# Hybrid encoder layer on eight cores: 24 split slots per head, gate slots in fours, wide weight slots in the last stage

## The chip, the cores and the metric

The kernel runs on the 8 cores of one Trainium2 chip, one program with different inputs on each core. The metric is the time of the slowest core in microseconds. The engines are TensorE (PE; PEld is its weight load), VectorE (DVE), ScalarE (ACT), GpSimd (POOL) and SyncE (SP), whose queue issues nearly all weight loads.

## The reference

One layer of a hybrid encoder, D = 2048, 8 heads of 128 in each branch, 512 prompt rows and 32 sample rows:

```
mod = silu(c) @ ada_w + ada_b -> (shift, scale, gate)
h   = RMSNorm(x) * (1 + scale) + shift
z   = h @ w_in            # q|k|v of A, gate A, beta, decay, q k v of B, gate B, merge gates A and B
A:  causal conv (4) + SiLU, gated delta rule in 64-frame blocks, RMSNorm per head, * silu(gate A)
B:  chunk-band softmax attention with a relative bias, * silu(gate B)
merged = sigmoid(mA) * (o_A @ w_proj_a) + sigmoid(mB) * (o_B @ w_proj_b)
y = x + gate * (merged @ w_out)
```

All weights are fp32 in HBM and are used at about full fp32 precision: an fp32r high part and an fp32r low part of both operands, three matmuls per product.

## The kernel before

Each of cores 0 to 3 owns 128 prompt rows, core 4 the sample, the others repeat core 4. A core computes k and v for up to 512 rows (it repeats the rows before its own) and the rest for its own 128.

The weights stream in slots of 256 KB (`SLOT` = 512 columns by 128 rows; a unit slot is 128 columns by 512 rows). One list, `SLOTS`, made by `weight_slots`, sets the order of everything: SP loads the slots in this order, ACT makes their high parts (`split_hi`), DVE or POOL their low parts (`split_lo`; `POOL_SHARE` of 12 go to POOL), TensorE multiplies. Landing places are a ring `raw` of 6 (`LAND`), in the last stage 10 (halves of the buffers gA and qB as well). A load waits until the low part of the slot that had its place is made. The split parts lie in rings of 6 places in the heads, 4 in the kv part, 8 in the last stage (`PART`), made up to 3, 2 or 5 slots ahead (`LEAD`, `split_ends`).

The stages, in order of the list:

- ada: 64 wide loads of 512 KB for shift and scale, multiplied in fp32 with the vector c.
- heads: for each of 8 heads 12 unit slots (k, v: 12 matmuls each; q: 8 short ones), with 20 slots of "own" blocks mixed between (3 matmuls of 512 columns each: two behind each k or v slot, one behind each q slot). Own blocks are the projections of the core's own rows: 0 and 1 gate A, 2 to 9 merge gates, 10 and 12 q of B, 11 and 13 gate B.
- own 10 and 11: 32 slots with nothing between.
- kv: 4 blocks of 16 kv slots (12 matmuls each) with fill between: own 12 and 13, then 64 gate slots, then 16 of the 32 slots of proj_a; the other 16 follow.
- proj_b (32 slots), then out (64 slots), column block after column block.

A gate slot is not split: one fp32 matmul takes the row c (32 columns, `cz`) against the landed weights, into one quarter of the partitions of bank `NAT` (quarter k % 4). After 16 slots of a column block `gate_row` copies the four partial rows, `gate_spread` sums them over all partitions with a matmul of ones, and `gate_add` adds the bias. The next column block starts when this is done.

The small steps of the recurrence and of the attention are hung between slots at "places" (`PLACE`): a kv slot or a k/v unit slot is four places, others one. `STEP` gives the places of a head's steps relative to the head's start (`GRID` = 56 places long), `BAND` those of the attention relative to the ends of the kv blocks (`K_AT`, `V_AT`). All engines walk the same list of places, each in order. In the last stage `merge` forms the merged block from a proj_b block, `merged_turn` transposes it, `merged_high` and `merged_low` split it, and `residual` ends an out block.

## Time and profile before

| | |
|---|---|
| median of 3 runs | 1091.99 us (1083.27 to 1096.28) |
| profiled execution | 1089.98 us, span of its slowest core 1088.2 us |
| spans of the cores | 1073.0 to 1088.2 us |
| TensorE busy | 969.8 us (89%), 6584 matmul instructions |
| DVE, ACT, POOL busy | 507.7, 451.8, 547.6 us |
| HBM read | 197.20 MB, 184 GB/s over the span |

The profile is one execution. A matmul's end is modelled, so two that follow each other overlap in the rows; the time between their starts is what one costs. An fp32 matmul is two instructions, one of fp32r is one.

### The profile page before, as it was taken

What the parts mean: (1) busy time and instruction counts of PE and PEld (TensorE: products, weight loads), DVE (VectorE), ACT (ScalarE), POOL (GpSimd) and SP (SyncE); (2) the same over time, 40 slices, a digit from 0 to 9 for tenths busy, and PEclk for the clock granted to TensorE, in tenths of its full rate; (3) what the DMA queues carried; (4) which work ended last, traced back from release to release, by engine and by line L of the source; (5) the groups of instructions that cost most, each with busy time, mean ns of one, the idle gap of its engine ahead of it and who ended that gap; (6) DMA issues with size and microseconds to landing.
All of it is one profiled execution on the core that took longest, in us unless ns stands there. A gap on an engine that the chain in (4) does not pass through costs nothing.

```text
span 1088.2 us, 17346 instructions; the slowest of 8 cores (1073.0 to 1088.2 us)
## 1 busy us (share of the span) xinstructions
PE 969.8 (89%) x6584; PEld 683.1 (63%) x6584; DVE 507.7 (47%) x931; ACT 451.8 (42%) x975; POOL 547.6 (50%) x513
## 2 busy tenths in 40 slices
PE   2586866999999999999999999999999997998877
PEld 0131133768787787878787866886555555777644
DVE  1012245464635455455546484346202118448866
ACT  1231123545455454545454555443312113446654
POOL 2002235675757676757676687567312128542212
PEclk9989868999999999999999999999999998999999
DMA  9899942555656555655556477567764665678996
GB/s 242 257 313 276 315 134 63 141 160 135 167 139 166 134 153 134 163 138 144 154 128 173 124 207 222 162 192 210 205 182 151 179 194 156 158 220 218 291 268 221
DMA packets 137605, 200.99 MB, mean 185 GB/s; under 512 B 11293, under 2 KB 63766, under 8 KB 136884
## 3 DMA queue, kind: packets, MB, share of 16 engines
q1 hardware_dynamic: 129024, 184.59, 59.9%
q10 hardware_dynamic: 8052, 14.66, 4.3%
q0 software_dynamic: 448, 0.65, 0.5%
q8 instruction: 52, 0.85, 0.3%
q14 instruction: 29, 0.24, 0.1%
HBM read 197.20 MB, written 2.66 MB: 184 GB/s over the span
## 4 chain that ended last, share of the span: by engine, by line
PE 64%; DMA 16%; DVE 7%; POOL 6%; issue 4%; ACT 2%; SPq 1%; ACTq 0%; POOLq 0%; DVEq 0%
PE ps L1802 26%; PE ps L1826 16%; DMA wide_raw<-in_ada_w 9%; PE ps L1546 3%; POOL wlo L527 3%; PE ps L1787 3%; PE ps L1488 3%; PE ps L1797 2%; DMA raw<-in_w_in 2%; PE ps L1821 2%; DVE wlo L527 2%; DMA raw<-in_w_out 2%; PE ps L1617 1%; DVE H L527 1%; PE ps L1604 1%
## 5 line engine op out<-in xcount | busy, mean ns | idle before, releaser
L527 POOL TENSOR_TENSOR wlo<-raw,whi 128x512 fp32r<-128x512 f32 x213 | 292.0, 1381 | 261.8 <-ACT whi L520 261.2
L1802 PE MATMUL ps<-whi,H 128*128 128x512 f32 x892 | 326.6, 414 | 20.6 <-POOL wlo L527 9.1
L520 ACT ACTIVATE whi<-raw 128x512 fp32r<-128x512 f32 x340 | 208.9, 632 | 243.9 <-DMA raw<-in_w_in 124.1
L1802 PEld LDWEIGHTS ps<-whi,H 128*128 128x128 f32 x892 | 169.0, 190 | 90.8 <-issue 24.8
L527 DVE TENSOR_TENSOR wlo<-raw,whi 128x512 fp32r<-128x512 f32 x127 | 109.6, 868 | 186.6 <-ACT whi L520 186.1
L1802 PE MATMUL ps<-wlo,H 128*128 128x512 f32 x446 | 176.1, 395 | 0.0
L1826 PE MATMUL ps<-H,whi 128*128 128x512 f32 x352 | 119.6, 422 | 0.0
L1787 PE MATMUL ps<-wide_raw,cz 128*32 128x512 f32 x256 | 72.5, 744 | 46.6 <-DMA wide_raw<-in_ada_w 45.3
L527 POOL TENSOR_TENSOR Ol<-raw,Oh 128x512 fp32r<-128x512 f32 x69 | 93.3, 1361 | 40.8 <-ACT Oh L520 40.6
L1802 PEld LDWEIGHTS ps<-wlo,H 128*128 128x128 f32 x446 | 85.1, 191 | 12.2 <-issue 0.5
L1456 POOL TENSOR_TENSOR H<-xT,H 128x512 fp32r<-128x512 f32 x16 | 23.2, 1468 | 123.4 <-ACT H L819 123.4
L520 ACT ACTIVATE Oh<-raw 128x512 fp32r<-128x512 f32 x96 | 59.1, 634 | 33.8 <-PE ps L1826 20.1
L1826 PE MATMUL ps<-H,wlo 128*128 128x512 f32 x176 | 71.4, 406 | 0.0
L1826 PEld LDWEIGHTS ps<-H,whi 128*128 128x128 f32 x352 | 62.9, 195 | 12.0
L1787 PEld LDWEIGHTS ps<-wide_raw,cz 128*32 128x32 f32 x256 | 10.3, 119 | 89.3 <-DMA wide_raw<-in_ada_w 79.3
L1802 PE MATMUL ps<-Oh,H 128*128 128x512 f32 x132 | 54.2, 424 | 0.4 <-POOL Ol L527 0.3
L1826 PE MATMUL ps<-H,Oh 128*128 128x512 f32 x160 | 53.6, 416 | 0.0
L1009 DVE TENSOR_TENSOR Vn<-U,ps 64x128 f32<-64x128 f32 x64 | 18.2, 285 | 55.1 <-PE ps L1604 54.9
L1797 PE MATMUL ps<-raw,cz 128*32 128x512 f32 x128 | 36.7, 604 | 4.1 <-DVE kB L1157 4.1
L1017 DVE SCALAR_TENSOR_TENSOR St<-St,glb,ps 128x128 f32<-128x128 f32 x64 | 22.1, 345 | 38.1 <-PE ps L1617 37.8
L1826 PEld LDWEIGHTS ps<-H,wlo 128*128 128x128 f32 x176 | 34.1, 194 | 7.9
L527 DVE TENSOR_TENSOR Ol<-raw,Oh 128x512 fp32r<-128x512 f32 x27 | 27.5, 1019 | 12.0 <-ACT Oh L520 11.8
(300 smaller groups left out, 1565.0 us busy)
## 6 DMA issues: line engine op xcount, KB each, us to landing
raw<-in_w_in SPq DMA_DIRECT2D x384, 256.0 KB, 3.4
wide_raw<-in_ada_w SPq DMA_DIRECT2D x64, 512.0 KB, 9.8
raw<-in_ada_w SPq DMA_DIRECT2D x64, 256.0 KB, 3.4
raw<-in_w_out SPq DMA_DIRECT2D x40, 256.0 KB, 7.4
raw<-in_w_proj_a SPq DMA_DIRECT2D x24, 256.0 KB, 4.9
raw<-in_w_proj_b SPq DMA_DIRECT2D x20, 256.0 KB, 4.9
sig<-in_x ACTq DMA_DIRECT2D x4, 1024.0 KB, 11.7
gA<-in_w_out SPq DMA_DIRECT2D x12, 256.0 KB, 7.8
```

What stands on the lines that cost most here:

```text
L520: act.activation(by_block(part(n, 0)), by_block(landing(n)), ACT.Copy).then_inc(s["hi"], 1)
L527: eng.tensor_tensor(by_block(part(n, 1)), by_block(landing(n)), by_block(part(n, 0)).bitcast(F32), ALU.subtract).then_inc(s[sem], 1)
L1009: dve.tensor_tensor(Vn[r, n % 2, :], U[r, n // 2, :], ps[r, STA, 0:P], ALU.subtract).then_inc(s["vn"], 1)
L1017: stt(S, S, glb[:, n % 2, h, t:t + 1], ps[:, STA, P:2 * P], ALU.mult, ALU.add).then_inc(s["ss_new"], 1)
L1456: pool.tensor_tensor(Hl[:, k, :], xT[:, k, :], Hh[:, k, :].bitcast(F32), ALU.subtract).then_inc(s["h_lo"], 1)
L1488: return pe.transpose(out, in_, eye[0:k, 0:k])
L1546: ins = mm(ps[o * CH:(o + 1) * CH, NAT + t // 2, at + i * CH:at + (i + 1) * CH], left[r, t, :], right(r, t), start=True, stop=True)
L1787: ins = mm(ps[32 * j:32 * j + 32, 2 * (c % 2) + half, :], cz[:, k, :], wide_raw[:, m % ADA_RING, half * SLOT:(half + 1) * SLOT], start=k = ...
L1797: mm(ps[32 * j:32 * j + 32, NAT, :], cz[:, k, :], landing(n), start=k < 4, stop=k >= KT - 4).then_inc(s["used"], 1)
L1802: ins = mm(out, x, part(n, low), start=first and m == 0, stop=final and m == 2)
L1821: mm(ps[:, ui % 2, 0:2 * Q_COLS].rearrange("p (a n) -> p a n", a=2), part(n, 0)[:, w], H[:, k, :, cols], start=k == 0, stop=k == KT - 1, s ...
L1826: ins = mm(ps[:, ui % 2, :], part(n, low)[:, w], x[:, k, :], start=k == 0 and m == 0, stop=k == KT - 1 and m == 2)
```

## The change

- Heads: 24 own slots in each head, two behind every unit slot; `GRID` becomes 60 places. Own 0 to 11 lie in the heads; own 12 and 13 follow them; the kv part has no own slots. Own 12 and 13 use banks 2 and 3 and the ring of 6 parts.
- Kv part: in each three kv slots four gate slots stand together behind the second one (16 groups); kv block 3 has two proj_a slots behind each kv slot, so only the last two proj_a slots stand behind the last kv slot.
- The gate: `cz` is 35 columns wide with c in column 3. Column block c reads columns 3-c to 35-c, so its row falls on row c of each quarter, and all 64 slots sum in one bank. One copy (`gate_rows`), then four `gate_pick` (DVE), `gate_spread` (TensorE) and `gate_add` (DVE), five places apart, from the end of kv block 3 on.
- Last stage: proj_b and out slots are loaded as wide slots, 128 rows by 1024 columns (512 KB, 4 KB a row), into five pairs of places; two column blocks advance side by side. A wide load waits for the low parts of both slots that had its pair. Banks, `merge` and `merged_turn` get places of their own. A split of the lead is not asked for when its landing place still holds an unused gate slot.

```diff
-    fill = [slot for b in range(10) for slot in block("own", b)]
+    fill = [slot for b in range(12) for slot in block("own", b)]
-        slots += mixed([("unit", h, u, c) for u in range(3) for c in range(4)], fill, [2] * 8 + [1] * 4)
-    slots += block("own", 10) + block("own", 11)
-    fill = block("own", 12) + block("own", 13)
-    for c in range(4):
-        fill += block("gate", c)
+        slots += mixed([("unit", h, u, c) for u in range(3) for c in range(4)], fill, [2] * 12)
+    slots += block("own", 12) + block("own", 13)
+    fill = [slot for c in range(4) for slot in block("gate", c)]
     for j in range(4):
         fill += block("proj_a", j, HEADS)
-    counts = [2] * 52 + [1] * 8 + [0] * 4
-    for c in range(4):
-        end = 24 + 8 * c
-        counts[end] -= 1
-        counts[end + 1] += 1
+    counts = [0, 4, 0] * 16 + [2] * 16
     slots += mixed([slot for b in range(4) for slot in block("kv", b)], fill, counts) + fill
-    for kind, count in (("proj_b", HEADS), ("out", KT)):
-        for j in range(4):
-            slots += block(kind, j, count)
-    return slots
+    for half in (0, 4):
+        for pair in (0, 2):
+            slots += [("proj_b", pair + side, k) for k in range(half, half + 4) for side in range(2)]
+    slots += [("out", side, k) for k in range(KT) for side in range(2)]
+    slots += [("out", 2 + side, k) for k in range(KT - 4) for side in range(2)]
+    return slots + [("out", 2 + side, k) for side in range(2) for k in range(KT - 4, KT)]
...
+WIDE_PLACES = (0, 2, 4, 6, 10)
+            LOAD_AFTER[-1] = [last_in(first), last_in(first + 1)]
...
-        while end < len(SLOTS) and end <= n + LEAD[PLACES[n]] and PART_BEFORE[end] < n:
+        while end < len(SLOTS) and sum(SPLIT[n + 1:end + 1]) <= LEAD[PLACES[n]] and PART_BEFORE[end] < n and (LAND_BEFORE[end] < n or SPLIT[LAND_BEFORE[end]]):
...
+        MERGE_AT, TURN_AT = [TAIL + at for at in (23, 26, 31, 34)], [TAIL + at for at in (26, 29, 34, 37)]
+        SPREAD = end_of("kv", 3) + 1
...
+                    sp.dma_start(dst, w[k * P:(k + 1) * P, SLOT * j:SLOT * (j + 2)]).then_inc(arrival(n)[0], 16)
...
+            def gate_rows():
+                dve.wait_ge(s["used"], LAST_SLOT["gate", 3] + 1)
+                dve.tensor_copy(mrow[:, :], bank(NAT)).then_inc(s["gate_row"], 1)
+            def gate_pick(c):
+                    dve.tensor_copy(pick[:, :], con[:, PICK, c:c + 1].to_broadcast([P, P])).then_inc(s["gate_pick"], 1)
...
+                mm(bank(NAT), pick[:, :], mrow[:, :], start=True, stop=True).then_inc(s["gate_ps"], 1)
...
-                if k == 0 and c:
-                    pe.wait_ge(s["gate_sb"], c)
-                mm(ps[32 * j:32 * j + 32, NAT, :], cz[:, k, :], landing(n), start=k < 4, stop=k >= KT - 4).then_inc(s["used"], 1)
+                mm(ps[32 * j:32 * j + 32, NAT, :], cz[:, k, 3 - c:35 - c], landing(n), start=c == 0 and k < 4, stop=c == 3 and k >= KT - 4,
+                   skip_group_check=True).then_inc(s["used"], 1)
```

## Rows read from the trace of the kernel before

**Rows 1.** The page's shares, first engine line: busy us, share, instructions.

```profile
PE 969.8 (89%) x6584; PEld 683.1 (63%) x6584; DVE 507.7 (47%) x931; ACT 451.8 (42%) x975; POOL 547.6 (50%) x513
```

**Rows 2.** Busy time by stage: stretch, length, busy us (instructions) per engine, clock, DMA share, GB/s.

```profile
245.00:600.00 355.00, 355.00 (x3433) 281.43 (x3435) 186.72 (x415) 178.19 (x441) 244.74 (x242) 1.00 0.55 148
632.00:672.00 40.00, 36.94 (x379) 25.78 (x378) 27.99 (x47) 24.70 (x54) 32.64 (x27) 1.00 0.79 224
673.00:743.00 70.00, 69.38 (x318) 56.67 (x319) 26.70 (x40) 30.87 (x54) 41.15 (x32) 1.00 0.63 175
744.00:820.00 76.00, 70.09 (x287) 40.99 (x286) 27.12 (x50) 18.18 (x36) 29.84 (x32) 1.00 0.71 211
820.00:901.00 81.00, 74.16 (x312) 44.03 (x312) 12.03 (x24) 14.56 (x27) 17.29 (x14) 1.00 0.57 171
901.00:971.00 70.00, 66.20 (x271) 51.03 (x272) 38.10 (x56) 26.72 (x50) 44.18 (x42) 0.95 0.58 160
...
1020.00:1084.00 64.00, 51.24 (x199) 35.95 (x197) 45.09 (x63) 37.31 (x63) 14.19 (x10) 0.97 0.91 267
```

**Rows 3.** TensorE's timeline: the first matmul of two heads' q slots.

```profile
333.90 0.39 PE L1821 MATMUL ps<-H,Oh 128*128 128x264 f32 x1
...
391.98 0.39 PE L1821 MATMUL ps<-H,whi 128*128 128x264 f32 x1
```

**Rows 4.** TensorE's timeline: first matmuls after kv block 3 (proj_a), three slots apart.

```profile
970.81 0.39 PE L1802 MATMUL ps<-whi,Oh 128*128 128x512 f32 x1
...
972.91 0.39 PE L1802 MATMUL ps<-whi,Oh 128*128 128x512 f32 x1
```

**Rows 5.** TensorE's timeline: kv slots and gate groups (L1797) in kv blocks 1 and 2.

```profile
798.90 0.50 PE L1802 MATMUL ps<-whi,H 128*128 128x512 f32 x1 [0.44 <-DVE wlo L527]
...
801.85 1.05 PE L1797 MATMUL ps<-raw,cz 128*32 128x512 f32 x4
802.83 0.50 PE L1802 MATMUL ps<-whi,H 128*128 128x512 f32 x1
...
871.70 1.06 PE L1797 MATMUL ps<-raw,cz 128*32 128x512 f32 x6
...
872.68 0.50 PE L1802 MATMUL ps<-whi,H 128*128 128x512 f32 x1
```

**Rows 6.** Gate slots: what TensorE waited for (us, times); the spread matmuls.

```profile
  DVE kB L1157: 4.1, 3
...
L1713 PE MATMUL ps<-mrow,ones x8: 590/592/592, 786.2 to 906.4; 128*128 128x512 f32 x8
```

**Rows 7.** TensorE's timeline: first matmuls of kv blocks 2 and 3.

```profile
820.07 0.47 PE L1802 MATMUL ps<-whi,H 128*128 128x512 f32 x1 [1.44 <-DVE vB L1065]
...
901.71 0.77 PE L1802 MATMUL ps<-whi,H 128*128 128x512 f32 x1 [4.15 <-DVE kB L1065]
```

**Rows 8.** Load to landing (page); high and low parts in the heads, 245 to 600 us.

```profile
raw<-in_w_in SPq DMA_DIRECT2D x384, 256.0 KB, 3.4
...
L527 POOL TENSOR_TENSOR wlo<-raw,whi 128x512 fp32r<-128x512 f32 x98 | 133.2, 1371 | 66.2 <-ACT whi L520 66.0
...
L520 ACT ACTIVATE whi<-raw 128x512 fp32r<-128x512 f32 x130 | 79.7, 635 | 49.8 <-PE ps L1826 31.7 <-DMA raw<-in_w_in 16.4 <-PE ps L1802 1.2
```

**Rows 9.** Busy time of core 0 (three rows) and core 4 (two), ada and last stage.

```profile
54.00:81.00 27.00, 23.13 (x108) 8.42 (x106) 4.83 (x14) 9.23 (x19) 0.00 (x0) 0.86 1.00 314
...
1006.00:1033.00 27.00, 23.62 (x107) 18.55 (x106) 23.85 (x34) 18.51 (x31) 7.05 (x5) 1.00 0.99 288
1033.00:1060.00 27.00, 20.59 (x73) 13.68 (x72) 16.23 (x23) 13.86 (x23) 5.25 (x4) 0.94 0.99 275
...
54.00:81.00 27.00, 21.45 (x100) 7.15 (x100) 4.91 (x14) 8.36 (x16) 0.00 (x0) 0.94 0.97 301
...
1033.00:1060.00 27.00, 22.70 (x87) 15.36 (x87) 19.46 (x28) 17.26 (x29) 6.74 (x5) 1.00 0.98 315
```

**Rows 10.** SP's queue: the first loads into the deep ring.

```profile
959.00 0.83 SPq L499 DMA_DIRECT2D gA<-in_w_proj_a  x2
```

More of the change, by code:

```diff
@@ L116, with last_in @@
 WINDOW_END = LAST_SLOT["kv", 3]
-LAND_IN = {"middle": range(RAW), "tail": (*range(RAW), 6, 7, 10, 11)}
+WIDE_PLACES = (0, 2, 4, 6, 10)
 ADA_ROUNDS = [0] * RAW + [len(range(r, len(ADA), ADA_RING)) for r in range(ADA_RING)]
-LAND, LAND_VALUE, LAND_BEFORE = [], [], []
-for at in range(len(SLOTS)):
-    ring = LAND_IN["middle" if at <= WINDOW_END else "tail"]
-    place = ring[at % len(ring)]
-    LAND_BEFORE.append(max([n for n in range(at) if LAND[n] == place], default=-1))
+LAND, LAND_SEM, LAND_VALUE, LAND_BEFORE, LOAD_AFTER = [], [], [], [], []
+SIGNALS, WIDE_SLOTS = list(ADA_ROUNDS), []
+def last_in(place):
+    return max([n for n, p in enumerate(LAND) if p == place], default=-1)
+for at, (kind, b, k, *_) in enumerate(SLOTS):
+    if kind not in ("proj_b", "out"):
+        place = first = at % RAW
+        LOAD_AFTER.append([last_in(place)])
+        SIGNALS[place] += 1
+    else:
+        wide = (kind, b // 2, k)
+        LOAD_AFTER.append(None)
+        if wide not in WIDE_SLOTS:
+            WIDE_SLOTS.append(wide)
+            first = WIDE_PLACES[(len(WIDE_SLOTS) - 1) % len(WIDE_PLACES)]
+            LOAD_AFTER[-1] = [last_in(first), last_in(first + 1)]
+            SIGNALS[first] += 1
+        first = WIDE_PLACES[WIDE_SLOTS.index(wide) % len(WIDE_PLACES)]
+        place = first + b % 2
+    LAND_BEFORE.append(last_in(place))
     LAND.append(place)
-    LAND_VALUE.append(16 * (LAND.count(place) + ADA_ROUNDS[place]))
+    LAND_SEM.append(first)
+    LAND_VALUE.append(16 * SIGNALS[first])
 SPLIT = [slot[0] != "gate" for slot in SLOTS]
@@ L135 @@
         continue
-    count = 8 if at > WINDOW_END else 6 if what == "unit" or (what == "own" and b < 12) else 4
+    count = 8 if at > WINDOW_END else 6 if what == "unit" or what == "own" else 4
     turn = sum(SPLIT[:at]) % count
@@ L480, in source @@
                     return w_in[rows_k, KV_COL[b]:KV_COL[b] + SLOT]
-                if kind == "out":
-                    return w_out[rows_k, SLOT * b:SLOT * (b + 1)]
-                if kind in ("proj_a", "proj_b"):
-                    return io[f"w_{kind}"][rows_k, SLOT * b:SLOT * (b + 1)]
+                if kind == "proj_a":
+                    return io["w_proj_a"][rows_k, SLOT * b:SLOT * (b + 1)]
                 h, u, c = slot[1:]
@@ L784, in _ @@
             steps += [(end_of("kv", 0) + 1, conv_rows), (K_AT[0] + BAND["turn_kq"] + 3 * K_STEP + 2, gate_bias)]
-            steps += [(end_of("proj_b", j) + 3, merged_high(j)) for j in range(4)]
+            steps += [(TURN_AT[j] + 1, merged_high(j)) for j in range(4)]
             steps += [(PLACE[AT["out", j, 4]], tail_load(j)) for j in range(4)] + [(end_of("out", j) + 2, tail_store(j)) for j in range(4)]
@@ L1192, in go @@
                     y = yo[:, j % 2, :]
[L1193 removed]
+                    link(dve.tensor_tensor(y, bank(OUT_BANK[j]), gate[:, SLOT * j:SLOT * (j + 1)], ALU.mult))
                     dve.tensor_tensor(y, y, xo[:, j % 2, :], ALU.add).then_inc(s["y_sb"], 1)
                 return go
[L1196 removed]
+            steps.append((end_of("gate", 3), gate_rows))
+            steps += [(SPREAD + 5 * c, gate_pick(c)) for c in range(4)] + [(SPREAD + 5 * c + 3, gate_add(c)) for c in range(4)]
             steps += [(end_of("proj_a", j), merge_a(j)) for j in range(4)]
[L1198 removed]
+            steps += [(MERGE_AT[j], merge(j)) for j in range(4)] + [(TURN_AT[j] + 1, merged_low(j)) for j in range(4)]
             steps += [(end_of("out", j) + 1, residual(j)) for j in range(4)]
@@ L1711, in go @@
                 def go():
-                    pe.wait_ge(s["gate_row"], c + 1)
-                    mm(bank(NAT), ones[:, :], mrow[:, :], start=True, stop=True).then_inc(s["gate_ps"], 1)
+                    pe.wait_ge(s["gate_pick"], c + 1)
+                    if c:
+                        pe.wait_ge(s["gate_sb"], c)
+                    else:
+                        pe.wait_ge(s["mrg_a"], 4)
+                    mm(bank(NAT), pick[:, :], mrow[:, :], start=True, stop=True).then_inc(s["gate_ps"], 1)
                 return go
-            steps += [(end_of("gate", c) + 3, gate_spread(c)) for c in range(4)]
+            steps += [(SPREAD + 5 * c + 1, gate_spread(c)) for c in range(4)]
             def merged_turn(j):
@@ L1721, in go @@
                         pe.wait_ge(s["m_lo"], j - 1)
+                    if j == 0:
+                        pe.wait_ge(s["pt"], HEADS)
+                    if j == 1:
+                        pe.wait_ge(s["gate_sb"], 4)
                     for b in range(4):
-                        ins = turn(ps[:, j % 2, b * P:(b + 1) * P], m1[:, b * P:(b + 1) * P])
+                        ins = turn(ps[:, TURN_BANK[j % 2], b * P:(b + 1) * P], m1[:, b * P:(b + 1) * P])
                     ins.then_inc(s["mT_ps"], 1)
                 return go
-            steps += [(end_of("proj_b", j) + 2, merged_turn(j)) for j in range(4)]
+            steps += [(TURN_AT[j], merged_turn(j)) for j in range(4)]
             def beta_rows():
```

94 lines of the change are left out of this document (44 added, 50 removed).

## The prediction

> **What bounds the kernel now.** I read the per-core spans first (1073.0 to 1088.2 us, clocks alike, so no core is an odd case), then the page's shares [rows 1], and then the busy time by stage [rows 2], because a share over the whole span hides that the stages have different limits. TensorE is busy 89% of the span. In the steady heads it is busy all of the time (355.0 of 355.0 us) while DMA engines are at 0.55: there only TensorE's own work counts. The four kv blocks (673 to 971 us) are nearly as full: the four windows of [rows 2] leave 0.6, 5.9, 6.8 and 3.8 us idle. The last stage is different: in the output projection (1020 to 1084 us) TensorE has 51 of 64 us, with DMA share 0.91, and 0.99 in the stretches of [rows 9]. So I cost the heads and the kv blocks as TensorE work plus named waits, and the output projection as transfer time.
>
> **Unit costs.** A slot of three matmuls with 512 columns costs 0.70 us of TensorE: three run back to back from 970.81 to 972.91 [rows 4]. A kv slot is twelve of them, 2.10 x 12/9 = 2.80. A kv slot and the pair of gate slots behind it repeat every 3.93 us (798.90 to 802.83) [rows 5], so a pair costs 1.13: 0.98 in the matmuls and the rest in the turn to 32-column work and back. The decisive row is another one: at 871.70 three gate slots (x6, two instructions each) take the same 0.98 us until the next kv matmul at 872.68. Each of the three writes another quarter of the columns, so they overlap.
>
> **Own slots into the heads.** 32 slots (blocks 10 and 11) move from behind the heads into them, and blocks 12 and 13 move out of the kv blocks into the place behind the heads. Heads: 32 x 0.70 = +22.4 us, four per head, on a period of 58.1 us (333.90 to 391.98) [rows 3]. Kv blocks: -22.4, as they were full there too. Net zero, with one wait to look at. The four extra slots of a head lie beside its q slots, where a slot is worth some 0.7 to 0.9 us of TensorE and not 1.4: now twelve such slots in a row, not eight. Behind them stand ring places: a load lands in 3.4 us (median), ACT splits it (0.635), and GpSimd takes 9 of 12 low parts at 1.37 [rows 8]. GpSimd's share is 0.75 x 1.37 = 1.03 us per slot, against about 0.94 that TensorE takes; the lead of three split slots covers the 12 x 0.09 = 1.1 us of that. So +0 to +1 us for the whole, and I take +1; the upper bound stands under the rivals.
>
> **Gate slots in fours.** 32 groups become 16. By the pair: 16 x 1.13 = -18.1 us. The fourth slot is not in the trace. From below it costs nothing (third slot: nothing), from above as much as a group by itself, 16 x 0.98 = +15.7. It is one more quarter like the third, so I stay near the lower end: +0.8. Together -17.3.
> Beside this, the Trainium skill (TensorEngine Tiling (Array Packing), Key Properties) says that changing the tiling mode drains TensorE; the trace agrees in that each gate group has about 0.15 us around its 0.98, and by that rule too it is the number of groups that is paid for.
>
> **Gate waits.** Today a gate chunk waits until the one before is spread and added: 4.1 us of TensorE in three waits [rows 6], 2.33 of it behind the load of the bias. With all chunks summed in one bank those are gone: -4.1. Four spread matmuls (2 x 0.592 pipelined, about 1.0 us) and their adds move past the kv blocks into the last stage; they cost there what they cost here, 0. They need four picks on DVE as well, but DVE loses 14 low parts from that stage at the same time.
>
> **Kv blocks otherwise.** The evacuation of a block's banks was partly covered by two fill slots behind its last kv slot (it still showed 1.44 and 4.15 us) [rows 7]. Two of three boundaries now have no fill between the blocks: +2.5, from 0 to 2.8 (twice 1.4). Feeding: four gate slots hold four of six ring places until used. The second kv slot of the next round is loaded only when the first gate slot is used. Its way is 3.4 + 0.635 + up to 1.37, about 5.5 us with the issue, and TensorE has the gate group and two kv slots, 1.1 + 5.6 = 6.7, before it needs it. Hidden when no step of ACT, DVE or GpSimd stands in between; I take +1.5 for 16 rounds, bounds 0 and 8 (0.5 us each). The attention steps are counted in places, and places go by faster now; they have some 2 us of slack: +0.5. Fourteen proj_a slots move into kv block 3, where they cost the same 0.70: zero here, and 9.8 us less TensorE work in the last stage, so again zero.
>
> **The entry to the last stage.** Today the deep ring (ten places) starts 15 us ahead: gA is filled from 959.00 [rows 10] for slots that TensorE reaches from 970.81 on [rows 4], and it finds them ready. Afterwards only two proj_a slots stand between the last kv slot and proj_b. Their split parts lie in space that the last kv slot frees, so TensorE waits for one split (0.635 and up to 1.37); then proj_b wants banks 2 and 3, whose evacuation ACT and DVE reach only behind the splits of the lead, some 4 us after the kv end, when the two slots are done at about 3. And the wide loads begin later, since each waits for the low parts of two slots. +3.5, bounds 0 and 8.
>
> **Wide slots.** Rows of 4 KB instead of 2 KB. The start of the kernel loads with 4 KB rows: core 0 gets 314 GB/s at share 1.00 (54 to 81), against 288 and 275 at 0.99 in the last stage. Core 4 speaks against it: 301 with the long rows, 315 with the short ones [rows 9]. The projection's 64 slots are 16.8 MB, of which the ring holds ten when it starts, so 54 x 0.262 MB = 14.1 MB: 50.1 us at 281.5 (the mean of core 0's two), 44.9 at 314. So -5.2 by core 0 and 0 by core 4; I take the middle, -2.5, and +1 as the upper bound (two halves must be free together).
> Trainium skill, DMA: Bandwidth & Descriptors (Where 436 GB/s comes from), holds HBM reads to about 358 GB/s per core whatever the transfer's shape; no window here reaches it. If that side is what limits, the term is 0, and the sum 2.5 us higher.
> The end: the last wide slot feeds the fourth last slot and the last one, and the four slots of column block 3 stand behind it in ACT's order. Today one slot stands behind the last landing. Four more splits of 0.635, partly beside TensorE: +2.3. The residual of block 2 is then hidden, as it was before.
>
> **Sum.** +1.0 (heads' feeding) -17.3 -4.1 +2.5 +1.5 +0.5 +3.5 -2.5 +2.3 = -12.6 us. From the profiled span of 1088.2 that is 1075.6. That execution took 1089.98 us, 2 us below the median of 1091.99; so about 1079 on the median's scale, 1.2% faster. A change under 1% can't be told from none by measuring this kernel.
>
> **Rivals.**
> *A. The heads starve (slower).* Twelve cheap slots in a row run faster than the ring and GpSimd can fill them. The stretch behind the heads is the same kind of row, 32 slots one after the other: it fills the window from 632 to 672, 1.25 us a slot, at DMA share 0.79 [rows 2], though it carries the last head's chain as well. If the twelve slots fall to that pace they take 15.0 instead of 11.3 us: +3.7 us per head, +29.6 in all (the one counted taken off), 1108. It decides from 3.1 us per head on, (10.9 for 1% + 12.6 + 1) / 8. Against it: TensorE in the heads has no idle time, and that stretch has 3.1 us only; the rest of its time is chain work. 10%.
> *B. The fourth gate slot does not overlap,* or the splits between interrupt the group: +14.9, 1094. Against it stands the triple. 7%.
> *C. The tail takes it back.* Entry at 8, wide slots at +1, kv feeding at 8: +4.5, +3.5 and +6.5, 1094 together, or half of that, 1086. Within 1% of before. 25%.
> *D. It gives more:* wide slots by core 0 (-2.7), entry hidden (-3.5), feeding free in kv and heads (-2.5), boundaries at half (-1): 1069. 20%.
> *E. It does not do what it says* (gate groups broken up by loads that come one at a time, 3 us behind each other): like B with the waits of one load, 1095. 3%.
> The forecast, 1073 to 1081, has 35%.
>
> **How the numbers follow.** Faster by over 1% (under 1081): the forecast and D, 55%. Within 1%: B, C and E, 35%. Slower: A, 10%. The range goes from D with some margin for terms that add up, 1060, to 1096, which holds B and C and leaves out A.
>
> **What the profile will show.** Heads: period 58.1 + 2.8 = 60.9 us with TensorE still without idle time; over 62 speaks for A. Gate groups: x8 at 0.98 to 1.1 us; 16 of them. TensorE's wait for the gate adds: none. Kv block 0 near 55 us instead of 69; the kv part as a whole about 265 instead of 297. At the kv end a gap of 2 to 4 us. Output projection: 60 to 62 us instead of 63.5. I would be wrong if heads or the tail show new waits of over 10 us, or if the proj_b stretch, now with four spreads, becomes a chain of DVE steps.

## The result and the profile after

The changed kernel takes 1130.58 us (median of 4 runs, 1126.81 to 1131.88) against 1090.28 us (median of 4, 1083.27 to 1096.28) for the one before: ratio 1.037, 95% interval 1.030 to 1.044, so 3.0 to 4.4% slower. The forecast was 1079, the range ended at 1096. The profiled execution has a span of 1125.0 us (1108.9 to 1125.0 over the cores) where the one before had 1088.2. All times below are read on its slowest core, core 6; those of the kernel before are of its slowest, core 0. Both cores run the same instructions, and where the choice of the core matters the mean over the eight is given.

The page's line of shares, which answers to [rows 1]. The busy time of TensorE is the same within 2 us; the 37 us are waiting and slower products, not more work.

```profile
PE 971.3 (86%) x6584; PEld 693.8 (62%) x6584; DVE 501.5 (45%) x920; ACT 446.4 (40%) x975; POOL 564.6 (50%) x524
```

Busy time by stage, columns as in [rows 2]: steady heads, the 32 slots behind them, kv blocks 0 to 3, and the last stage in two parts.

```profile
245.00:600.00 355.00, 346.16 (x3130) 271.14 (x3128) 179.75 (x384) 177.38 (x436) 253.44 (x240) 1.00 0.56 150
674.00:709.00 35.00, 31.71 (x317) 23.92 (x315) 25.13 (x41) 21.90 (x47) 27.57 (x24) 1.00 0.77 233
714.00:774.00 60.00, 58.55 (x261) 41.40 (x261) 11.55 (x24) 10.10 (x20) 13.71 (x13) 0.96 0.47 148
774.00:851.00 77.00, 63.79 (x271) 43.97 (x269) 24.87 (x46) 17.57 (x35) 29.45 (x32) 0.89 0.55 163
851.00:918.00 67.00, 60.46 (x286) 43.40 (x284) 9.50 (x19) 14.30 (x26) 18.48 (x15) 0.97 0.52 168
918.00:1005.00 87.00, 75.70 (x310) 58.46 (x310) 41.69 (x61) 34.11 (x63) 53.88 (x49) 0.94 0.58 163
1005.00:1051.00 46.00, 35.07 (x161) 26.22 (x160) 33.15 (x52) 24.98 (x47) 12.87 (x9) 0.89 0.73 208
1051.00:1125.00 74.00, 57.33 (x214) 41.70 (x212) 51.09 (x71) 37.05 (x65) 13.50 (x10) 0.91 0.80 237
```

Three things differ. The heads, full before (355.0 of 355.0), now have 8.8 us idle in 355 and fewer instructions in it. The kv windows have waits of up to 6 us. And the granted clock of TensorE, 1.00 in the first three kv windows of [rows 2] and 0.95 in the fourth, is 0.96, 0.89, 0.97 and 0.94 in them, and 0.89 to 0.91 in the last stage.

*Heads.* TensorE's timeline, the first matmul of two heads' q slots, as in [rows 3]:

```profile
406.26 0.39 PE L1859 MATMUL ps<-H,whi 128*128 128x264 f32 x1
...
469.36 0.39 PE L1859 MATMUL ps<-H,whi 128*128 128x264 f32 x1
```

A head takes 63.1 us here and 63.0 to 64.0 elsewhere, where 58.1 was measured before and 60.9 forecast. From the first to the last product of a head's four q slots it took 8.5 us with three own slots between them; it takes 13.3 to 14.5 us with six. The rest of the period is as long as it was and holds one own slot more. The heads end at 672 us and not at 633. Of the 8.8 us that TensorE is idle in the window, 3.6 wait for ScalarE's copies of the recurrence's output, 3.0 for steps of the inversion on VectorE and 1.0 for low parts of GpSimd:

```profile
PE ps L1635 <- ACT o_nat L661: 3.6, 5, 1.3
```

*Gate groups.* The timeline, as in [rows 5]: four slots (x8, two instructions each) from 757.91 to the next kv matmul at 758.90.

```profile
757.91 1.06 PE L1834 MATMUL ps<-raw,cz 128*32 128x512 f32 x8
758.90 0.50 PE L1840 MATMUL ps<-whi,H 128*128 128x512 f32 x1
```

0.99 us for four slots: the fourth one is free, like the third. Small steps that hang between the slots break three of the 16 groups into shorter ones.

*Kv.* The border from block 0 to block 1, on three engines (TensorE, ScalarE, VectorE). Such borders showed 1.44 and 4.15 us before [rows 7].

```profile
773.99 0.39 PE L1840 MATMUL ps<-whi,H 128*128 128x512 f32 x1
779.51 0.76 PE L1840 MATMUL ps<-whi,H 128*128 128x512 f32 x1 [5.13 <-DVE kB L1093]
...
771.38 0.63 ACT L548 ACTIVATE whi<-raw 128x512 fp32r<-128x512 f32 x1 [3.31 <-DMA raw<-in_w_in]
775.64 1.26 ACT L548 ACTIVATE whi<-raw 128x512 fp32r<-128x512 f32 x2 [3.63 <-DMA raw<-in_w_in]
...
776.81 1.06 ACT L706 COPY kB<-ps 128x512 f32<-128x512 f32 x2
...
776.94 1.22 DVE L555 TENSOR_TENSOR wlo<-raw,whi 128x512 fp32r<-128x512 f32 x1 [4.20 <-ACT whi L548]
778.09 1.28 DVE L1093 COPY kB<-ps 128x512 f32<-128x512 f32 x2
```

Read it backwards. TensorE waits for VectorE's part of the evacuation (L1093), which starts at 778.09. VectorE stood before a low part (L555), which waited 4.20 us for the high part. ScalarE made that at 775.64, after 3.63 us of waiting for the load; its own evacuation (L706) stood behind it too. Block 0 had been done since 774.4, after 59.9 us where it took 69 before and near 55 was forecast. The same chain gives 5.66 us at the entry to kv and 5.90 us at the border to block 3; 4.88 us before the product at 803.52 wait for the normalised k. Over the kv part, from its first to its last kv product, TensorE is busy 258.8 of 290.8 us and idle 32.0; before it was busy 280.8 of 297.4 us and idle 16.6 (stretch, length, TensorE busy, clock, DMA share, GB/s; after, then before):

```profile
714.50:1005.30 290.80, 258.80 (x1124) 0.94 0.54 162
```

```profile
673.60:971.00 297.40, 280.84 (x1191) 0.99 0.62 180
```

The borders between the blocks take 13.2 us of it (5.5 before) and low parts 6.8 (5.8 before). The steps of the attention take 11.2 us, and they took nothing before:

```profile
PE ps L1519 <- POOL kB L1421: 4.9, 1, 4.9
PE ps L1693 <- ACT qT L748: 3.2, 2, 2.9
PE ps L1715 <- ACT shared L763: 3.1, 1, 3.1
```

Where the chain starts is in the view of waits: ScalarE's for landings in kv, after (714 to 1005) and then before (674 to 971), with us in total, times, longest:

```profile
ACT whi L548 <- DMA raw<-in_w_in: 130.7, 38, 12.5
```

```profile
ACT whi L520 <- DMA raw<-in_w_in: 85.7, 24, 7.9
```

What a wait costs beyond itself is in the clock column. Four stretches of 4 us around that border:

```profile
772.00:776.00 4.00, 2.38 (x11) 1.65 (x9) 0.69 (x1) 0.36 (x2) 0.00 (x0) 1.00 0.75 267
776.00:780.00 4.00, 0.49 (x1) 0.50 (x2) 2.42 (x3) 1.86 (x4) 1.77 (x2) 0.65 0.48 172
780.00:784.00 4.00, 4.00 (x11) 3.00 (x10) 2.76 (x6) 0.26 (x1) 2.53 (x3) 0.50 0.12 38
784.00:788.00 4.00, 4.00 (x21) 2.33 (x21) 0.00 (x0) 0.00 (x0) 0.00 (x0) 1.00 0.26 32
```

Behind the 5.13 us without work TensorE is granted 0.50 (1.2 of 2.4 GHz) and does 11 matmuls in the 4 us in which it then does 21: some 2 us lost there. The 4.88 us wait is followed by the same, 12 matmuls from 804 to 808 at 0.51. In the kv part there are seven such stretches: behind each of the six waits of 2.9 us and more (the one at the entry included), and behind one of 1.86 us. TensorE is busy in them for 27.8 us at 0.50, which full clock would have done in 13.9. The kernel before had two, with 6.4 us of work in them.

*Last stage.* Its entry, TensorE and VectorE:

```profile
1011.97 0.47 PE L1840 MATMUL ps<-whi,Oh 128*128 128x512 f32 x1 [3.51 <-DVE vB L1093]
...
1017.32 1.19 PE L1748 MATMUL ps<-mrow,pick 128*128 128x512 f32 x1 [4.35 <-DVE sig L1196]
...
1010.44 1.28 DVE L1093 COPY vB<-ps 128x512 f32<-128x512 f32 x2
...
1013.61 1.29 DVE L1180 COPY pick<-con 128x128 f32<-128x128 f32 x1
1014.82 1.76 DVE L555 TENSOR_TENSOR H<-raw,H 128x512 fp32r<-128x512 f32 x1
1016.51 0.67 DVE L1196 SCALAR_TENSOR_TENSOR sig<-sig,ps 128x512 f32<-128x512 f32 x1
```

The evacuation of block 3 stands behind the splits and costs 3.51 us; the first spread waits another 4.35 us for VectorE's addition (L1196), which frees the bank. The stage takes 120 us where it took 117. From the last kv product to the first product of the output projection it takes 48.5 us (49.3 before), though 9.8 us of proj_a work have left that stretch. The output projection itself takes 66.5 us up to its last product (63.4 before, 60 to 62 forecast), at less DMA share and a lower clock; after, then before:

```profile
1053.80:1120.30 66.50, 54.52 (x201) 0.90 0.84 247
```

```profile
1020.30:1083.70 63.40, 50.91 (x197) 0.97 0.91 267
```

Together, from span to span: heads +39.4 (their end 672.2 for 632.8), the row behind them -2, the wait at the kv entry +3.7, kv -6.6 (290.8 for 297.4), last stage +2.5: +37. On the mean of the eight cores the first kv product comes 38.7 us later, kv is 6.0 us shorter (289.1 for 295.1) and the last stage 4.3 us longer (118.6 for 114.3), +37.0 as well. By its terms the forecast had +23 for the heads, -30 for kv (it gives 14 proj_a slots more to it) and -6.5 for the last stage.

### The profile page after: what moved, and what is told of

Read it like the earlier page. It is cut to its first block, busy times and chain, and to the rows that moved or that the text cites. A ratio compares the mean times of both kernels' runs of the same rounds, so it can differ in the third digit from the quotient of the medians.

```text
span 1125.0 us, 17316 instructions; the slowest of 8 cores (1108.9 to 1125.0 us)
## 1 busy us (share of the span) xinstructions
PE 971.3 (86%) x6584; PEld 693.8 (62%) x6584; DVE 501.5 (45%) x920; ACT 446.4 (40%) x975; POOL 564.6 (50%) x524
## 4 chain that ended last, share of the span: by engine, by line
PE 49%; DMA 18%; POOL 11%; DVE 10%; issue 6%; ACT 5%; SPq 1%; ACTq 0%; POOLq 0%; DVEq 0%
PE ps L1840 22%; PE ps L1864 12%; DMA wide_raw<-in_ada_w 9%; DMA raw<-in_w_in 6%; POOL wlo L555 6%; PE ps L1826 2%; PE ps L1577 2%; PE ps L1519 2%; ACT whi L548 2%; DVE wlo L555 2%; DMA raw<-in_w_out 1%; POOL Ol L555 1%; PE ps L1834 1%; PE ps L1635 1%; PE ps L1773 1%
## 5 line engine op out<-in xcount | busy, mean ns | idle before, releaser
L555 POOL TENSOR_TENSOR wlo<-raw,whi 128x512 fp32r<-128x512 f32 x215 | 296.9, 1391 | 268.2 <-ACT whi L548 267.9
L1840 PE MATMUL ps<-whi,H 128*128 128x512 f32 x812 | 301.6, 424 | 31.3 <-DVE kB L1093 11.0
L555 DVE TENSOR_TENSOR wlo<-raw,whi 128x512 fp32r<-128x512 f32 x124 | 112.1, 911 | 207.5 <-ACT whi L548 207.3
L1864 PE MATMUL ps<-H,whi 128*128 128x512 f32 x512 | 173.9, 421 | 0.0
L555 POOL TENSOR_TENSOR Ol<-raw,Oh 128x512 fp32r<-128x512 f32 x79 | 106.6, 1358 | 67.6 <-ACT Oh L548 67.4
L1864 PE MATMUL ps<-H,wlo 128*128 128x512 f32 x256 | 102.4, 400 | 0.0
L1864 PEld LDWEIGHTS ps<-H,whi 128*128 128x128 f32 x512 | 89.2, 193 | 16.0
L1840 PEld LDWEIGHTS ps<-wlo,H 128*128 128x128 f32 x406 | 80.5, 198 | 13.9 <-issue 1.2
L1840 PE MATMUL ps<-Oh,H 128*128 128x512 f32 x212 | 81.7, 420 | 0.0
L1826 PEld LDWEIGHTS ps<-wide_raw,cz 128*32 128x32 f32 x256 | 10.7, 119 | 89.0 <-DMA wide_raw<-in_ada_w 78.1
L548 ACT ACTIVATE Oh<-raw 128x512 fp32r<-128x512 f32 x106 | 63.3, 634 | 2.0 <-DMA raw<-in_w_in 1.6
L1864 PEld LDWEIGHTS ps<-H,wlo 128*128 128x128 f32 x256 | 49.0, 192 | 11.3
L1840 PEld LDWEIGHTS ps<-Oh,H 128*128 128x128 f32 x212 | 40.1, 189 | 8.4
L1840 PE MATMUL ps<-Ol,H 128*128 128x512 f32 x106 | 41.8, 395 | 0.0
L1859 PE MATMUL ps<-H,whi 128*128 128x264 f32 x128 | 35.4, 352 | 1.2 <-POOL wlo L555 1.2
```

The costliest lines, as they stand in the source:

```text
L548: act.activation(by_block(part(n, 0)), by_block(landing(n)), ACT.Copy).then_inc(s["hi"], 1)
L555: eng.tensor_tensor(by_block(part(n, 1)), by_block(landing(n)), by_block(part(n, 0)).bitcast(F32), ALU.subtract).then_inc(s[sem], 1)
L1826: ins = mm(ps[32 * j:32 * j + 32, 2 * (c % 2) + half, :], cz[:, k, 3:35], wide_raw[:, m % ADA_RING, half * SLOT:(half + 1) * SLOT], start= ...
L1840: ins = mm(out, x, part(n, low), start=first and m == 0, stop=final and m == 2)
L1859: mm(ps[:, ui % 2, 0:2 * Q_COLS].rearrange("p (a n) -> p a n", a=2), part(n, 0)[:, w], H[:, k, :, cols], start=k == 0, stop=k == KT - 1, s ...
L1864: ins = mm(ps[:, ui % 2, :], part(n, low)[:, w], x[:, k, :], start=k == 0 and m == 0, stop=k == KT - 1 and m == 2)
```

## Experiments

Ratios are to the kernel before, run on the same chip. Runs named e are edits of the changed kernel, g and i build up from the kernel before, h are g1 with less feeding.

**e1: the lead counted in slots again.** The changed kernel counts only split slots in the lead, so ScalarE may be asked for a slot six places on.

```
-  sum(SPLIT[n + 1:end + 1]) <= LEAD[PLACES[n]] and PART_BEFORE[end] < n ...
+  end <= n + LEAD[PLACES[n]] and PART_BEFORE[end] < n ...
```

> The changed kernel, but a split may be asked for at most LEAD slots ahead in the list, gate slots counted, as before the change. Theory L (ACT makes high parts in list order, and with gate slots not counted it is asked for a slot up to six places ahead, whose load stands behind the burst of gate loads; ACT blocks on that landing while bank evacuations and attention steps queue behind it): the waits of TensorE at the starts of kv blocks 0 to 3 (5.66, 5.13, 2.18 and 5.90 us) and before the turns and values of the attention (4.87, 2.92, 3.14) fall to 1.5 to 2 us and about 1 us each; the time falls by 12 to 20 us, to about 1.020 to 1.026 of the kernel before. Rival F (the waits come from the missing fill slots at the borders and from the burst of loads itself): no change, 1.033 to 1.040, borders still at 5 us. Heads stay at a period of 63.2 us.

Measured 1.0259 (1.023 to 1.029), 1.1% less than the changed kernel. The kv entry fell to 1.62 us and the first border to 1.47; ScalarE's waits for landings in kv fell from 130.7 to 88.0 us, and the kv part is 277.1 to 279.4 us long on the eight cores, where the changed kernel has 286.6 to 292.2. New ones came, 5.44 us for a low part, and the border to block 3 stayed:

```profile
910.78 0.76 PE L1840 MATMUL ps<-whi,H 128*128 128x512 f32 x1 [5.04 <-DVE kB L1093]
```

So the lead is one cause, worth about 11 us in kv, and not the largest.

**e2: GpSimd makes 7 of 12 low parts in the heads, not 9.**

```
-POOL_SHARE = [9, 7, 2]
+POOL_SHARE = [7, 7, 2]
```

> The changed kernel with 7 instead of 9 of 12 low parts on GpSimd in the heads. Theory P (in the twelve-slot stretch of each head GpSimd works without a break at 1.3 to 1.6 us a low part, so it sets the pace): the period of a head falls from 63.2 to 61 to 61.5 us, the time by 14 to 18 us, to about 1.020 to 1.024 of before. Rival R (the ring of six with its 3.3 us landing sets the pace): period unchanged within 0.5 us. Rival D (DVE has its own chain of the head in this stretch and gets late): period longer, 64 us or more.

1.0349 (1.032 to 1.038), head period 62.0 to 62.8 us, between what P and R expected. Some 1.0 us a head (62.4 against 63.3 on the mean of six): GpSimd alone doesn't set the pace. The time of the whole kernel doesn't differ from the changed kernel's beyond the uncertainty.

**e3: gate groups begin one kv slot earlier, in twos.** `counts = [2, 2, 0] * 16 + [2] * 16`.

> The changed kernel with its gate slots in pairs (2, 2, 0 behind three kv slots) and not in fours; places and everything else as changed. Theory Q (a group costs 1.13 us whether of two or four): 16 more groups, +18 us of TensorE work. Theory L beside it: the splits are then asked for only four places ahead and the loads come in smaller bursts, so 10 to 20 us of the waits at the kv borders go. Sum between -2 and +8 us against the changed kernel, 1.035 to 1.045 of before, with borders below 3 us and 32 groups of about 1 us. If the waits stay at 5 us, it is the missing fill, and the time rises by 18 us, 1.053.

1.0487 (1.044 to 1.054), about 13 us above the changed kernel and above the expected range. The first border is gone, and yet it is slower: TensorE is busy 276.4 us in the kv part, 17.6 more than in the changed kernel, with 3.4 us less idle time. That is 1.1 us for each of the 16 groups more, the forecast's 1.13: as TensorE's work, the fours are worth what it took them for.

```profile
713.10:1018.10 305.00, 276.42 (x1124) 0.95 0.53 155
```

**e4: 20 own slots per head, blocks 10 to 13 as one row of 64 behind the heads** (in it GpSimd makes 7 of 12 low parts, where blocks 10 and 11 had 9 in the heads).

> The changed kernel with 20 own slots per head as before the change (one behind each q slot), and own blocks 10 to 13 (64 slots) in one row behind the heads. Theory H (a head is lengthened by its four slots, 2.8 us, and by 2.3 us more of feeding in the twelve-slot stretch): the period of a head returns to 58.1 us, 8 x 5.1 = 41 us shorter; the row behind the heads grows by 32 slots at 0.8 to 1.0 us, 26 to 32 us. Sum -9 to -15 us against the changed kernel, 1.022 to 1.028 of before. Rival: the 2.3 us come from the other place grid (steps of two heads meeting differently), then the period also returns to 58.1, but the row behind the heads runs at 0.70 to 0.75 us a slot, -18 us. If the row runs at 1.2 us a slot the sum is zero.

1.0319 (1.027 to 1.037), less gain than the 1.022 to 1.028 expected. The head period is exactly 58.1 us again, and the row takes 73 us for 64 slots, 1.1 a slot. The 32 slots cost 34 to 37 us there (against the rows of 32 in the two kernels) and 39 in the heads; the forecast had 22 for them anywhere. The waits of kv (5.21, 4.62, 4.89, 5.00 us) and of the last stage (3.90, 3.86 us) stayed: these are not made by the heads.

**e5: each wide slot as two loads with rows of 2 KB.**

> The changed kernel, but each wide slot is loaded as two 256 KB halves with rows of 2 KB instead of one 512 KB load with rows of 4 KB; order, places and consumers are the same. Theory (the last stage is slow by its waits at the entry and the merges, not by its transfers): ratio 1.034 to 1.040, last stage 121 us. Rival (a wide load as one signal arrives later than two halves would): 2 to 5 us faster than the changed kernel, ratio 1.032 or less.

1.0409 (1.034 to 1.048): no gain. The rows' length is not the cause; that long rows pay isn't seen either.

**g1: the kernel before with the heads' edit alone.**

```
...
-  fill, [2] * 8 + [1] * 4)
+  fill, [2] * 12)
-  slots += block("own", 10) + block("own", 11)
+  slots += block("own", 12) + block("own", 13)
...
-  counts = [2] * 52 + [1] * 8 + [0] * 4
+  counts = [0] * 16 + [2] * 36 + [1] * 8 + [0] * 4
...
```

> The kernel before with one part of the change: 24 own slots per head instead of 20 and own blocks 12 and 13 as the row behind the heads; gate slots one at a time (in kv blocks 1 to 3, block 0 has no fill) and the last stage as before. Theory H (the denser heads cost what the trace of the changed kernel shows, 5.1 us per head, and kv gets back only the 32 slots at 0.70 us): 40 - 22 = +18 us and at most 2 less in the row, ratio 1.015 (1.010 to 1.020), head period 63. Rival (in the changed kernel the heads were slow for another part of the change, the lead counted in split slots; with the lead of before they cost the +1 us of the prediction): ratio 0.998 to 1.004, head period 61.

1.0242 (1.019 to 1.030), above the 1.010 to 1.020 expected: two thirds of the whole loss, with the old lead and no groups of four. Period 62.8 to 64.2. Kv gave back only 13.5 us (712.6 to 996.5, where it was 673.6 to 971.0): its waits for GpSimd's low parts rose. TensorE, kv of g1 and then of before:

```profile
PE ps L1802 <- POOL wlo L527: 14.4, 10, 3.1
```

```profile
PE ps L1802 <- POOL wlo L527: 5.4, 6, 1.9
```

**g2: the kernel before with the groups of four alone.** Own blocks 12 and 13 stay in kv block 0; the spreads follow in kv, eight places apart.

```
+  counts = [2] * 16 + [0, 4] * 16 + [0] * 8 + [2] * 8
...
+  SPREAD = end_of("gate", 3) + 1
```

> The kernel before with only the gate slots in groups of four in one bank; their four spreads (pick, product, addition) follow in the kv part, eight places apart, ahead of proj_a; heads, the lead of before and the last stage as before. Theory (groups of four are worth their 17.3 us and the 4.1 us of waits for the additions, where neither heads nor lead are touched): ratio 0.981 (0.976 to 0.987). Rival (the burst of four loads, for which ScalarE waits, costs as much as it gives wherever it stands): ratio 0.995 to 1.01, with waits of 3 to 6 us at the kv borders.

0.9945 (0.991 to 0.998): next to the rival's range and far from the theory's. The kv part, counted with the same work, is 12 us shorter (11 on the mean of the cores), not 21. Behind it the third proj_a block now waits 6.05 us for VectorE, which takes back some of that.

**g3: g2 with the changed last stage.** 

> The same heads, lead, groups of four and spreads as the run beside it with only the groups of four, but the last stage of the changed kernel (wide slots of 1024 columns, pairs of blocks) with 16 proj_a slots ahead of it. Its distance to that run is what the wide slots are worth alone: by the prediction's term -2.5 + 2.3 us with its entry waits hidden behind the 16 proj_a slots, so the two within 0.5% of each other and about 0.981. Rival W (wide loads themselves stall the last stage): over 5 us slower than the run beside it.

1.000 (0.997 to 1.003), 0.55% or 6.8 us over g2: rival W, by which the changed last stage costs over 5 us.

**g4: g2 with the spreads six places apart.** `counts` is `[2] * 16 + [0, 4] * 16 + [0] * 6 + [2] * 8 + [0] * 2`.

> The kernel before with groups of four (g2), with the four spreads six places apart instead of eight, so that proj_a 0 and 1 end two kv slots before the kv part does. In g2 the third proj_a block waited 6.05 us for the addition of the second behind the work of the kv end, and the granted clock stood at half for some us behind it. Theory C (a wait of that length costs itself and about 3 us of half clock after it): 6 to 9 us less than g2, ratio 0.987 (0.984 to 0.990). Rival (VectorE is late at that place whatever the order, the wait moves): ratio 0.993 to 0.997.

0.9952 (0.992 to 0.999), the rival's end. The 6.05 us are gone, and 4.56 us for the transposed probabilities, 2.78 for a selector and 2.64 for a low part stand in the same 70 us. The gain of the wait that went isn't seen in the time.

**g5 and e6: the load of the kv slot behind a group goes ahead of the four gate loads,** in g4 and in the changed kernel.

```
+  if slot[0] == "gate" and slot[2] % 4 == 0 and SLOTS[n + 4][0] == "kv":
+      order.remove(n + 4)
+      order.insert(order.index(n), n + 4)
```

> g4 with one thing more: the load of the kv slot that follows a group of four gate slots is issued ahead of the four gate loads; slots, places and all waits are otherwise the same. Theory L (what is late behind a group is the next kv slot's high part, because its load stands behind four gate loads): the eight or so waits of 1.4 to 3.4 us for low parts in the kv part go, 6 to 12 us less than g4, ratio 0.978 (0.974 to 0.983). Rival (the transfers of gates and kv share one stream, the gate loads are then the late ones, or GpSimd's own work makes the low parts late): same as g4 within 0.3%.

> The changed kernel with only that order of loads. Theory L: ScalarE's blocked stretches of 3.6 to 8.0 us in kv shorten by about 3 us each, the border waits of 5.13 and 5.90 us and the 4.87 us one halve, with less half clock: 10 to 18 us less than the changed kernel, ratio 1.022 (1.018 to 1.030). Rival (ScalarE waits for the ring place or for the whole burst, not for the order in it): ratio 1.033 to 1.040.

g5 0.990 (0.987 to 0.993), e6 1.0357 (1.031 to 1.040). In g5 TensorE's waits for low parts in kv nearly vanish. Kv of g4 (672 to 973) and of g5 (668 to 958):

```profile
PE ps L1805 <- POOL wlo L524: 10.6, 6, 2.6
PE ps L1805 <- DVE wlo L524: 5.9, 4, 2.7
```

```profile
PE ps L1810 <- POOL wlo L529: 2.3, 1, 2.3
PE ps L1810 <- DVE wlo L529: 0.5, 1, 0.5
```

The kv part of the profiled core is 12 us shorter (298.1 to 285.8), but g4's profiled execution took 1088.99 us, at the slow end of its 1079.67 to 1088.99. By the ratios g5 gains 0.5% over g4, and the two intervals touch: less than the theory, more than the rival. In the changed kernel the order does nothing that can be told from none.

**e7: e1 and e6 together.**

> The changed kernel with the lead counted in slots again (e1) and the load of the kv slot issued ahead of the four gate loads (e6). Theory L+ (the order of the loads pays only where ScalarE isn't blocked further ahead, as it did from g4 to g5, 0.5%): ratio 1.019 to 1.023 against 1.026 of e1 alone, the 5.44 us wait for a low part gone. Rival (three kv slots per group leave the loads enough time, what is left is VectorE's queue at the kv ends): as e1, 1.024 to 1.028.

1.0253 (1.022 to 1.028), as e1: the rival. The wait of 5.44 us for a low part is still there (5.42). There three kv slots stand between groups, and what is late is not the load behind the four; that it is VectorE's and ScalarE's queues is argued, not shown.

**h1: g1, own slots in the heads load half of their columns, from the second head on. h2: their parts are made for half the columns as well.** The products stay whole; these own blocks hold other values than the reference's.

> The kernel before with 24 own slots per head (g1), where from head 1 on the own slots of the heads load only their first 256 columns (128 KB instead of 256 KB); all else, the splits and products too, is the same; the other half of the slot holds older data, so the results of these blocks are not the reference's. Theory D (the 12 slots of a q stretch take 13.3 us, 1.1 us a slot, because that is what their transfers of 256 KB take at some 240 GB/s): head period 61 or less, q stretch 11 us, 14 to 22 us less than g1, ratio 1.005 to 1.011. Rival E (ScalarE, VectorE and GpSimd make the parts no faster): period stays at 63, ratio 1.020 to 1.028.

> g1 (24 own slots per head) with halved loads as in h1, and from head 1 on the high and low parts of the heads' own slots are made for their first 256 columns only; the products are left whole (the other half multiplies older parts, so these blocks are not the reference's). With it transfers, ScalarE, VectorE and GpSimd all have about half the work for these slots. Theory P (what is left of the 5.1 us per head is TensorE's own work: an own slot laid among the small products of the q stretch costs it about 0.88 us, not 0.70, with 0.5 or less of waits): head period 61.5 to 62.3, ratio 1.014 to 1.022. Rival F (the making of the parts sets the pace): period 60.9, i.e. 0.70 a slot, ratio 1.008 to 1.012.

h1 1.025 (1.015 to 1.035), period 62.8 us with DMA share 0.40 (300 to 600 us) where g1 has 0.53: transfers alone do not set the pace. h2 1.0097 (1.006 to 1.013), period 60.6, TensorE without idle time again:

```profile
459.91 0.39 PE L1831 MATMUL ps<-H,whi 128*128 128x264 f32 x1
...
520.52 0.39 PE L1831 MATMUL ps<-H,whi 128*128 128x264 f32 x1
```

```profile
245.00:600.00 355.00, 355.00 (x3323) 282.31 (x3323) 183.18 (x406) 154.17 (x450) 197.59 (x250) 1.00 0.41 108
```

So an own slot costs TensorE itself (60.6 - 58.1) / 4 = 0.63 us when its feeding is halved, and the rival F holds: of the 63.4 us that a head of g1 takes on the mean of six, 2.8 go with the feeding, 0.5 of them with the transfers alone (h1) and 2.3 when the making of parts is halved too. Which of the three engines weighs most isn't shown. In the changed kernel's heads GpSimd's low part takes 1392 ns on the mean of both names that its tile has (1366 before), VectorE's 801 (754 before), and TensorE's waits are for ScalarE's copies (3.6 us, above) and VectorE's inversion steps more than for parts:

```profile
L1577 PE MATMUL ps<-Sm,Mn 64*64 64x64 f32 x400 | 11.5, 230 | 1.9 <-DVE Sm L1011 1.9
...
L1859 PE MATMUL ps<-H,whi 128*128 128x264 f32 x85 | 23.2, 347 | 1.0 <-POOL wlo L555 1.0
```

**i1: g5 with a spread's selector built one spread earlier.** `pick = sb("pick", [P, 2, P])`.

> g5 (groups of four, spreads in the kv part, kv load ahead of the four gate loads) with the selector of a spread built one spread earlier, in two buffers instead of one, so that VectorE's copy is not in the chain between two spreads. Theory C: the 2.96 us wait for it (897.53 in g5) goes and with it its half clock, 2 to 4 us less than g5, ratio 0.987. Rival (the spread then waits for the addition before it, which stands in the same queue): same as g5 within 0.3%, 0.990.

0.988 (0.981 to 0.995), median 1074.77 against 1087.58: the fastest of all runs. Its difference from g5 (0.990) is within the uncertainty, so theory and rival aren't decided by the time. The 2.96 us wait is gone.

**i2: g5 with the changed last stage. i3: i2 with narrow loads in the ring of ten places, pairs of blocks kept. i4: i2 with the fourth proj_a block in bank 0.**

> g5 with the changed kernel's last stage (wide slots, pairs of blocks side by side) behind 16 proj_a slots. Theory W (wide slots cost the last stage what g3 cost over g2, 0.55%): ratio 0.993 to 0.999. Rival (g3's cost came from the 6.77 us wait at its entry and the half clock after it, which this order doesn't have): same as g5 within 0.3%.

> The kernel beside it (pairs of blocks side by side) with each 512-column slot loaded by itself, in the ring of ten places of the kernel before. Theory R (five places of 512 KB come free later than ten of 256 KB, as a place waits for both of its halves): 3 to 6 us less than i2, ratio as g5's. Rival O (it is the order by pairs, with its merges two at a time, that costs): same as i2 within 0.3%.

> i2 (g5 with the changed last stage), but the fourth proj_a block collects in bank 0, as in the kernel before, and not in the one bank of all four. In i2 its first product waited 4.91 us, in i3 7.57 us, for VectorE's addition of the third, queued behind the kv evacuation. Theory B (that bank, not the width or the pairs, is what the changed last stage costs): the wait goes with its half clock, 5 to 9 us less than i2, ratio 0.992 to 0.996. Rival O (the pairs' order of merges costs): 1.000 as i2.

i2 1.0004, i3 1.0001, i4 1.001 (all within 0.996 to 1.004), g5 0.990. All three have the pairs, two have wide loads, one has none: the width of a load is worth nothing in the time of the slowest core. The mean span of the eight cores is 2 us shorter with narrow loads (1076.2 in i3, 1078.4 in i2); no gain of wide ones is seen anywhere. i2 and i3 show a new wait in the timeline:

```profile
973.53 0.77 PE L1845 MATMUL ps<-whi,Oh 128*128 128x512 f32 x1 [4.91 <-DVE sig L1201]
```

```profile
972.75 0.77 PE L1816 MATMUL ps<-whi,Oh 128*128 128x512 f32 x1 [7.58 <-DVE sig L1172]
```

i4 takes it away and is no faster: theory B fell, and i3 and i4 both agree with rival O. By exclusion the order by pairs, with its banks and merges, costs the 1%. The cost lies behind the kv part: from the last kv product to the end it is 114.4 us in g5 on the mean of the cores, 119.9 in i3 and 123.3 in i2 and i4, while the kv parts are within 2 us of g5's. How the pairs do it stays open. Full transfers in that stretch don't tell the kernels apart: from 990 to 1020 us the DMA share is 0.94 in i4 and 0.97 in the faster g5.

## Why the prediction was wrong, step by step

It failed in its step "heads' feeding +1.0". The forecast priced an extra own slot at 0.70 us of TensorE plus 1 us for the whole, because GpSimd's 1.03 us a slot seemed covered by the lead. TensorE's price was about right (0.63 by h2). The feeding cost 2.3 us a head more than foreseen, 16 us in all (+39.4 for the heads against +23.4), and no single engine's share explains it: less on GpSimd gives 1.0 us a head (e2), half the transfers 0.5 (h1), half of everything 2.8 (h2). The comparison of 1.03 with TensorE's 0.94 us a slot had a slip in it as well: the 0.94 is 11.3 us over twelve slots, and of the 11.3 the 8.5 that were read from the trace hold seven slots and not eight. It is the mechanism of rival A, with 2.3 us a head where it was priced at 3.7 and was to decide from 3.1; by itself it would have brought the forecast to about +0.3%. So rival A had the direction right, and the +3.7% needed the other steps as well.

- *Own slots moved, net zero.* The cost of a slot depends on the stage it comes from and the one it goes to. It cost 1.23 us in the heads (39.4 us for 32), and leaving kv gave back 13.5 us, 0.42 a slot (g1). That is +26 us alone, the difference that g1 measured.
- *Gate slots in fours, -17.3.* The group is right: x8 in 0.99 us, and 1.1 us of TensorE's work for each group saved (e3). Of the gain, g2 shows only 0.55% of the whole time and g5 1.0%. A part of the rest is that the next kv slot's parts come late when its load stands behind four gate loads: in g4 TensorE waits 16.5 us for low parts in kv, in g5 2.8. Where the remainder went isn't shown.
- *Gate waits, -4.1.* They went, and in the changed kernel the spread's own 4.35 us took their place in the last stage. The forecast put the spreads there at nothing.
- *Kv borders, +2.5, feeding +1.5 (0 to 8), attention steps +0.5.* The borders grew by 7.7 us, the waits for low parts by 1.0, and the waits for the attention, which had been given 2 us of slack without a row for it, by 11.2. The feeding was followed on TensorE's side (6.7 us against 5.5), not on ScalarE's: with only split slots counted in the lead it blocks on a landing, and evacuations and attention stand behind it in its queue. e1 puts that at 1.1% of the time, 12 us; no experiment separates the rest. By its terms kv was to take 267.9 us (297.4 - 22.4 - 17.3 - 4.1 + 9.8 + 4.5); it took 290.8. Of the 22.9 us, 15.0 are idle time (32.0 against 16.6 - 4.1 + 4.5) and 7.9 are time in which TensorE was busy longer than its work was to take.
- *The clock* was no term. The stretches at half clock behind the waits cost kv 13.9 us, against 3.2 before: 10.7 more, enough for those 7.9.
- *Entry to the last stage, +3.5 (0 to 8).* The entry waits were 1.50, 3.51 and 4.35 us, 9.4 in all; the last was not in the sum. By the forecast's terms the stretch up to the output projection was to take 43.0 us (49.3 - 9.8 + 3.5); it took 48.5.
- *Wide slots, -2.5.* 0 by e5 and i3. The Trainium skill (DMA: Bandwidth & Descriptors, Where 436 GB/s comes from) gives about 358 GB/s per core as the limit of HBM. The trace doesn't show that limit acting: the output projection ran at 247 GB/s, and the term came out as 0 far below it. *End, +2.3:* not separated. The output projection with its end took 71.2 us, where 67.9 - 2.5 + 2.3 = 67.7 were forecast, and the new last stage as a whole costs 0.55% (g3) to 1.0% (i2).

By parts measured alone: heads +2.4% (g1), lead +1.1% (e1), last stage +0.5 to 1.0% (g3, i2), groups of four -0.5 to -1.0% (g2, g5). The sum, +3.0 to 4.0%, holds the +3.7% of the change. The interactions among them were not all measured.

## What to carry to other kernels

A slot of work has no price of its own: before moving one, count what each engine that prepares it has to spare in the stage that receives it, and test it with all of that work halved, not one engine at a time. When a rule lets an in-order engine run further ahead, ask what it will block on and what stands behind it in its queue. Price a wait of some 5 us on TensorE at half as much again, for the products behind it that ran at half clock here. And keep a part of a bundle that pays by itself: the groups of four, with the kv load ahead of them, made a kernel 1.0% faster than the one before (g5), and 1.2% with the selectors built earlier (i1).

## What the hardware showed that was not expected

- Waits of 5.13 and 4.88 us in the kv part were each followed by about 4 us at a granted clock of 0.50, with 11 and 12 matmuls in 4 us in place of 21; after that it was 1.00 again. Shorter waits had it too: 2.93, 3.15 and 1.86 us, while one of 2.19 us had none. The kernel before had it twice in kv block 3, the one kv window of [rows 2] below 1.00: behind the 4.15 us wait [rows 7], and behind one of 1.87 us at 920.30:

```profile
922.00:925.00 3.00, 3.00 (x8) 0.50 0.50 79
```

- Four column tiles of 32 overlap fully: four gate slots take 0.99 us, as three did (0.98 [rows 5]).
- Rows of 2 KB and 4 KB make no difference to the time of the kernel that can be told from none (1.0001 in i3 and 1.0004 in i2, 1.0409 in e5 and 1.0366 for the changed kernel).
- The same low part takes a little longer in the denser heads: 801 ns on VectorE against 754, 1392 on GpSimd against 1366. Why isn't shown.
